# Two transformer blocks on one core: gate pieces moved into the attention units, layers written out, seams reordered

## The edit

Every `Fori` over the two layers becomes a Python loop, so each layer has its own instructions, and the reset of the step counters goes. The start loads the identity apart from the other constants and orders loads, masks and the first weight splits anew. The copy and the split of piece 2 of the next layer move from the end of a layer behind its first transposes; the constants of layer 1 are loaded ahead of the feed-forward of layer 0. In the second block `DURING` gives units 8 to 11 two gate pieces each. They go through bank 3, VectorE copies them out (to `nat` and the arena), and four sigmoids in place follow later. The transposes of the attention outputs begin right behind the last values, their groups are split straight from the bank, and half of those of the windowed heads come after the first branch piece.

```diff
-DURING = [[1, 3, 5], [7, 9, 11], [13, 15, 17], [18], [19], [20], [21, 22]]
+DURING = [[1, 3, 5], [7, 9, 11], [13, 15, 17], [18], [19], [20], [21, 22], [], [23, 24], [25, 26], [27, 28],
+          [29, 30]]
...
-    + [(4 + (p - 23) % 2, f"z{p}") for p in range(23, 31)]
-    + [(4 + p % 2, f"bd{p}") for p in range(4)] + [(4 + p % 2, f"bs{p}") for p in range(4)]
+    + [(p % 2, f"bd{p}") for p in range(4)] + [(4 + p % 2, f"bs{p}") for p in range(4)]
...
-        sig = arena[:, 0:4096].rearrange("p (t c) -> p t c", t=TT)
+        sig_d, sig_s = nat, arena[:, 0:2048].rearrange("p (t c) -> p t c", t=TT)
+        ys = arena[:, 6656:8704].rearrange("p (t c) -> p t c", t=TT)
... SyncE
-            sp.dma_start(cc[:, :], a["cc"]).then_inc(tables_in, 16)
+            sp.dma_start(cc[:, 0:P], a["cc"][:, 0:P]).then_inc(ident_in, 16)
             load(0, 0)
-            sp.dma_start(arena[:, 0:(len(LEVELS) + 1) * P], a["masks"]).then_inc(masks_in, 16)
-            for s in range(1, SLOTS):
-                load(s, s)
+            load(1, 1)
+            sp.dma_start(cc[:, P:CC_W], a["cc"][:, P:CC_W]).then_inc(tables_in, 16)
+            load(2, 2)
+            sp.dma_start(E[:, 0:(len(LEVELS) + 1) * P], a["masks"]).then_inc(masks_in, 16)
...
-            with sp.Fori(0, LAYERS) as l:
+            for l in range(LAYERS):
... TensorE
-            pe.wait_ge(tables_in, 16)
-            with pe.Fori(0, LAYERS) as l:
+            pe.wait_ge(ident_in, 16)
+            for l in range(LAYERS):
...
-                if 12 <= p < 18:
+                if 12 <= p < 18 or p >= P_GATE:
...
                 values(l, u, units[u], pT2, o, ends, u < 8)
-                between()
-            pe.wait_ge(once("arena_free"), 1)
-            for p in range(23, 31):
-                rows_piece(l, p, f"z{p}")
-            pe.wait_ge(once("y_ready"), 1)
-            transposes(l, [f"dT{g}" for g in range(2)], yd)
-            transposes(l, [f"sT{g}" for g in range(4)], nat)
+                if u < 11:
+                    between()
+                else:
+                    wait_emptied(pe, l, "o0_1")
+                    transposes(l, [f"dT{g}" for g in range(2)], yd)
+                    wait_emptied(pe, l, "o1_1")
+            transposes(l, [f"sT{g}" for g in range(2)], ys)
...
+                if i == 0:
+                    pe.wait_ge(once("y_ready"), 1)
+                    transposes(l, ["sT2", "sT3"], ys, first=2)
... ScalarE
+            def first_upper(l, s):
+                upper(piece(l, s), s, l * (PIECES1 // SLOTS) + 1)
...
-                more(nunits, -1)
...
-            act.wait_ge(x_ready, 1)
+            act.wait_ge(x_in, 16)
             norm(0, lambda h, t: None)
-            for s in range(SLOTS):
-                upper(s, s, 1)
-            with act.Fori(0, LAYERS) as l:
-                step[0] = 0
-                act.sem_clear(act_step)
+            for l in range(LAYERS):
                 split_hi(l, [f"hT{g}" for g in range(4)], 0)
+                for s in range(SLOTS) if l == 0 else [2]:
+                    first_upper(l, s)
...
+                if l + 1 < LAYERS:
+                    act.wait_ge(acts_ready, l * acts_per_layer + 12)
+                    load_layer(l + 1)
                 ffn(l, P_FFN, UNITS1)
-                load_layer(1)
                 norm(l * 2 + 2, added(l))
...
-            for p in range(23, 31):
-                wait_piece(act, piece(l, p))
-                ...
-                empty(l, f"z{p}", act.activation(sig[:, :, c0:c0 + CW],
-                                                 src[:, :].rearrange("p (t c) -> p t c", t=TT), ACT.Sigmoid))
-                wait_emptied(act, l, f"z{p}")
-                ahead(l, p)
-            split_hi(l, ["dT0", "dT1"], 4, aux_r)
-            ...
+            turned_r(["dT0", "dT1"], lambda g: aux_r[:, g * 512:(g + 1) * 512], 4)
+            turned_hi(l, ["sT0", "sT1"], 6)
+            for h in range(2):
+                hs = slice(h * 512, h * 512 + 512)
+                wait_emptied(act, l, "z26")
+                act.activation(sig_d[:, :, hs], sig_d[:, :, hs], ACT.Sigmoid).then_inc(once("sigmoid_ready"), 1)
+            turned_hi(l, ["sT2", "sT3"], 8)
+            ... the same two sigmoids for sig_s, behind z30
...
-            split_hi(l, [f"mT{g}" for g in range(4)], 10)
+            turned_hi(l, [f"mT{g}" for g in range(4)], 10)
... VectorE
-                more(nunits, -1)
...
-            dve.sem_inc(x_ready, 1)
-            dve.wait_ge(masks_in, 16)
-            then(dve.tensor_copy(masks[:, :], arena[:, 0:(len(LEVELS) + 1) * P]))
-            dve.wait_ge(tables_in, 16)
             norm_bias(0)
-            for i in range(SLOTS):
-                lower(i, i)
-            with dve.Fori(0, LAYERS) as l:
+            for l in range(LAYERS):
                 norm(l * 2, inc_normed)
                 split(l, [f"hT{g}" for g in range(4)], layer_const("attn_g"), 0)
+                if l == 0:
+                    low(l, 0)
+                    dve.wait_ge(tables_in, 16)
...
+                if l == 0:
+                    low(l, 1)
+                low(l, 2)
                 evac_z(l, 0, "z0")
...
-            dve.wait_ge(layer_in, LAYERS * 48 + 48)
             norm(2 * LAYERS, lambda t, ins: then(ins))
...
             split(l, [f"hT{g}" for g in range(4)], sg_("mix_g"), 0)
+            low(l, 2)
             def take_projection(p):
+                if p >= P_GATE:
+                    dst = sig_d if p < P_GATE + 4 else sig_s
+                    c = (p - P_GATE) % 4 * CW
+                    ins = dve.tensor_copy(dst[:, :, c:c + CW], src[:, :].rearrange("p (t c) -> p t c", t=TT))
...
-            split(l, ["dT0", "dT1"], None, 4, ...)
-            split(l, [f"sT{g}" for g in range(4)], None, 6, at=xs_at)
+            for n, name in enumerate(["dT0", "dT1"]):
+                dve.wait_ge(acts_hi, l * acts_per_layer + 4 + n + 1)
+                empty(l, name, tt(aux_r[:, 1024 + n * 512:1536 + n * 512], src[:, :],
+                                  aux_r[:, n * 512:(n + 1) * 512].bitcast(F32), ALU.subtract))
+            turned_lo(l, ["sT0", "sT1"], 6)
+            turned_lo(l, ["sT2", "sT3"], 8)
...
-            split(l, [f"mT{g}" for g in range(4)], None, 10)
+            turned_lo(l, [f"mT{g}" for g in range(4)], 10)
```

More of the change, by code:

```diff
@@ L102 @@
 PROJ_FIRST = [0, 2, 4, 6, 8, 10, 12, 14, 16]
-DURING = [[1, 3, 5], [7, 9, 11], [13, 15, 17], [18], [19], [20], [21, 22]]
+DURING = [[1, 3, 5], [7, 9, 11], [13, 15, 17], [18], [19], [20], [21, 22], [], [23, 24], [25, 26], [27, 28],
+          [29, 30]]
 PROJ_ORDER = PROJ_FIRST + [p for ps in DURING for p in ps]
 PROJ_AT = {p: n for n, p in enumerate(PROJ_ORDER)}
-assert sorted(PROJ_ORDER) == list(range(P_GATE))
+assert sorted(PROJ_ORDER) == list(range(P_BRD))
 LC_SIZES = dict(attn_g=KC, ffn_g=KC, w_small=KC * (GATES + RANK), pos_k=LP, pos_v=LP, w2_k=2 * HD,
@@ L351, in build_program @@
         acts_hi, acts_ready = sem("acts_hi_ready"), sem("acts_ready")
-        x_ready, rms_ready, normed = sem("x_ready"), sem("rms_ready"), sem("normed_ready")
+        rms_ready, normed = sem("rms_ready"), sem("normed_ready")
         squared, bias_ready = sem("x_half_squared"), sem("rms_bias_ready")
-        x_in, tables_in, masks_in = sem("x_landed"), sem("tables_landed"), sem("masks_landed")
+        x_in, ident_in, tables_in, masks_in = (
+            sem("x_landed"), sem("ident_landed"), sem("tables_landed"), sem("masks_landed"))
         const_in, layer_in = sem("second_constants_landed"), sem("layer_constants_landed")
@@ L639, in cols_piece, with transposes @@
                 return w
-            def transposes(l, names, src, per=2, norm_no=None):
+            def transposes(l, names, src, per=2, norm_no=None, first=0):
                 for g, name in enumerate(names):
@@ L648, in transposes @@
                         for c in range(per):
-                            o = (g * per + c) * P
+                            o = ((g + first) * per + c) * P
                             ins = pe.transpose(out[:, (c * TT + t) * P:(c * TT + t + 1) * P],
@@ L971, in _ @@
             for u in range(12):
-                fills = iter(DURING[u] if u < len(DURING) else [])
+                fills = iter(DURING[u])
                 def between():
@@ L1275, in ffn @@
                     unit(u)
-                more(nunits, -1)
             def load_layer(l):
                 for dst, src in ((lc[:, :], a["lc"]), (w_up[:, :], a["w_up"])):
-                    act.dma_start(dst, src[bass.ds(l, 1)].rearrange("a p n -> (a p) n")).then_inc(layer_in, 16)
-                act.dma_start(lrow[:, :], a["lrow"][bass.ds(l, 1)].broadcast_to([P, R_W])).then_inc(layer_in, 16)
+                    act.dma_start(dst, src[l]).then_inc(layer_in, 16)
+                act.dma_start(lrow[:, :], a["lrow"][l:l + 1, :].broadcast_to([P, R_W])).then_inc(layer_in, 16)
             act.wait_ge(once("eps_ready"), 1)
             load_layer(0)
-            act.wait_ge(x_ready, 1)
```

(75 more changed lines are left out.)

## The program it belongs to

```python
def second_block(x, g_mix, w_in, sinks, w_br_dil, w_br_swa, w_out, ...):
    h = rmsnorm_2(x, g_mix[l])
    proj = h @ w_in[l]
    q_d, k_d, v_d, q_s, k_s, v_s, gate_d, gate_s = split_cols(proj, IN_WIDTHS)
    y_dil = dilated_attention(q_d, k_d, v_d)              # 24 heads, merged to 512 columns
    y_swa = swa_sink_attention(q_s, k_s, v_s, sinks[l])   # 16 heads, 1024 columns
    mixed = (jax.nn.sigmoid(gate_d) * (y_dil @ w_br_dil[l])
             + jax.nn.sigmoid(gate_s) * (y_swa @ w_br_swa[l]))
    x = x + mixed @ w_out[l]
    x = x + hier_moe(rmsnorm_2(x, g_ffn[l]), ...)
```

## The kernel as it stood

| what | value |
|---|---|
| median of three runs | 1967.11 us (1963.32 to 1970.28) |
| the profiled execution | 1969.09 us, span 1967.3 us, mean granted clock 0.929 |
| TensorE busy | 1774.2 us (90%) |
| VectorE busy | 1308.0 us (66%) |
| ScalarE busy | 1048.0 us (53%) |
| share of TensorE in the chain that ended last | 83%; VectorE 9%, issue 4%, ScalarE 3%, DMA 1% |
| one split of a piece (`w_lo`) on VectorE | 2292 ns |
| one copy of a piece (`w_hi`) on ScalarE | 1910 to 1917 ns |

### Profiler output for the unedited kernel

The page is one execution under the profiler, slowest core; times in us unless marked ns, Lnnn a source line. Parts: engine busy times, 40 slices in busy tenths (PEclk is TensorE's granted clock), DMA queues, the critical chain, the costliest instruction groups (busy, mean ns, idle before and its releaser), DMA issues.

```text
span 1967.3 us, 28501 instructions
## 1 busy us (share of the span) xinstructions
PE 1774.2 (90%) x10496; PEld 1570.8 (80%) x10496; DVE 1308.0 (66%) x1443; ACT 1048.0 (53%) x1082; POOL 0.2 (0%) x4
## 2 busy tenths in 40 slices
PE   4979899969887999698988989489999999999997
PEld 3968799959776999598878889378888888888885
DVE  3787444446874554555435256679999999999996
ACT  2345434334363334433324333278888888888885
POOL 0000000000000000000000000000000000000000
PEclk8988899989888999899978689599999999999999
DMA  5232255531331455533311134259888888888884
GB/s 219 95 142 86 69 209 192 180 138 68 126 129 65 174 189 184 180 135 129 129 65 43 44 131 148 80 208 340 329 334 334 335 338 326 336 337 333 332 334 155
DMA packets 53567, 379.81 MB, mean 193 GB/s; under 512 B 6080, under 2 KB 6256, under 8 KB 8176
## 3 DMA queue, kind: packets, MB, share of 16 engines
q1 hardware_dynamic: 52096, 374.78, 51.6%
q10 hardware_dynamic: 1392, 3.97, 0.6%
HBM read 377.68 MB, written 1.05 MB: 193 GB/s over the span
## 4 chain that ended last, share of the span: by engine, by line
PE 83%; DVE 9%; issue 4%; ACT 3%; DMA 1%; DVEq 0%; ACTq 0%; SPq 0%
PE banks L586 22%; PE banks L588 22%; PE banks L587 22%; PE banks L1094 3%; PE banks L707 2%; PE banks L620 2%; PE banks L681 2%; DVE arena L1541 2%; PE banks L693 1%; PE banks L650 1%; PE banks L1112 1%; DVE w_lo L1541 1%; DMA arena<-in_masks 1%; DVE x L1541 1%; ACT arena L1238 1%
## 5 line engine op out<-in xcount | busy, mean ns | idle before, releaser
L1541 DVE TENSOR_TENSOR w_lo<-raw,w_hi 128x2048 fp32r<-128x2048 f32 x293 | 669.5, 2292 | 253.9 <-ACT w_hi L1150 214.9
L1150 ACT ACTIVATE w_hi<-raw 128x2048 fp32r<-128x2048 f32 x138 | 263.4, 1910 | 348.7 <-PE banks L588 321.6
L1473 ACT ACTIVATE w_hi<-raw 128x2048 fp32r<-128x2048 f32 x155 | 295.3, 1917 | 56.4 <-PE banks L588 55.0
L586 PE MATMUL banks<-w_hi,xT_hi 128*128 128x256 f32 (+2 forms) x912 | 303.7, 333 | 12.0 <-DVEq L1635 7.0
L588 PE MATMUL banks<-w_lo,xT_hi 128*128 128x256 f32 (+2 forms) x912 | 299.5, 328 | 0.0
L587 PE MATMUL banks<-w_hi,xT_lo 128*128 128x256 f32 (+2 forms) x896 | 293.4, 327 | 0.0
L586 PE MATMUL banks<-xT_hi,w_hi 128*128 128x256 f32 x968 | 279.6, 289 | 0.5 <-DVE xT_lo L1541 0.5
L587 PE MATMUL banks<-xT_hi,w_lo 128*128 128x256 f32 x968 | 277.5, 287 | 0.0
L588 PE MATMUL banks<-xT_lo,w_hi 128*128 128x256 f32 x968 | 277.2, 286 | 0.0
L586 PEld LDWEIGHTS banks<-w_hi,xT_hi 128*128 128x128 f32 x912 | 177.8, 195 | 27.8 <-issue 8.2
L586 PEld LDWEIGHTS banks<-xT_hi,w_hi 128*128 128x128 f32 x968 | 189.9, 196 | 5.0 <-issue 3.3
(11 more groups left out here) (283 smaller groups left out, 2483.9 us busy)
## 6 DMA issues: line engine op xcount, KB each, us to landing
raw<-in_stream SPq DMA_DIRECT2D x301, 1024.0 KB, 4.8
xT<-in_stream SPq DMA_DIRECT2D x52, 1024.0 KB, 4.8
lc<-in_lc ACTq DMA_DIRECT2D x3, 570.5 KB, 3.9
cc<-in_cc SPq DMA_DIRECT2D x1, 1249.0 KB, 9.1
x<-in_x SPq DMA_DIRECT2D x1, 1024.0 KB, 5.1
out<-nat SPq DMA_DIRECT2D x1, 1024.0 KB, 4.0
lrow<-in_lrow ACTq DMA_DIRECT2D x3, 288.0 KB, 5.4
arena<-in_masks SPq DMA_DIRECT2D x1, 512.0 KB, 13.2
```

What stands on the lines that cost most here:

```text
L586: pe.matmul(out, stat[0], mov[0], start=first, stop=False)
L1150: act.activation(w_hi[:, s, :], raw[:, s, :], ACT.Copy).then_inc(hi_ready, 1)
L1473: act.activation(w_hi[:, j % SLOTS, :], src, ACT.Copy).then_inc(hi_ready, 1)
L1541: return dve.tensor_tensor(out, a_, b_, op)
```

## Timing with the edit

Faster: a run takes 2.4% less time than it did.

The changed kernel took 1920.15 us (median; 1917.24 to 1921.21), the kernel before 1968.27 us in the same rounds: ratio 0.9757, 95% interval 0.9735 to 0.9779. The forecast was 1921 us in a range of 1906 to 1942.

A forecast was written before the change was run, and what follows sets the result against it. The prediction took VectorE to bound the start and TensorE's half clock to slow units 8 to 11; savings of 16 + 11 + 13 + 8 = 48 us gave 1919 us, taken as 1921, range 1906 to 1942.

The forecast's parts named there:

- Start: Start of the kernel: with the order changed, first transposes begin near 10 us instead of 27.11; 16 us saved.
- Layer ends: Both layer ends: moving a weight piece's copy and split saves 4 us twice, 3.14 us of issue goes once; together 11 us.
- Units 8 to 11: Attention units 8 to 11 and gates: two gate pieces per unit give clock about 0.95; about 72 us instead of 85.
- Behind the last unit: After the last gate piece: transposes beginning with the last values, split and sigmoids behind, cut 12 us by some 8 us.
- The strongest case against: Units 8 to 11 and branches: clock stays at half, which eats the other 35 us and ends near 1980 us.

## Review

### Why the prediction was right in sum, and where its terms missed

The kernel went from 1968.3 to 1920.2 us, 48 us, and 48 were forecast. That the sums agree so closely is luck: of the four terms three were too small, by 1, 5.5 and 3 us, and one was wrong, by 9.5 us the other way, and they cancelled.

**The main cause is three gains of about equal weight.** Work left the path at the start (17 us) and at the two layer ends (16.5 us), and TensorE got a higher clock in attention units 8 to 11 (16 us); the stretch behind the last unit takes back 1.5 us net. Undone one at a time, the old start cost 17.9 us, the weight copies and splits at the layer ends 11.1 us, and the gates in a row behind the units 14.3 us. The last figure is a mix, as the gates' shared bank added 5.4 us there and other places took 6.7 us back.

**Start: 16 us forecast, 17 measured.** The step was that nothing but order held the first normalisation: the masks and tables, 8.50 us of waiting, and three weight splits. The first transposes moved from 27.11 to 9.26 us, and with the old start put back they were at 27.38 us and the kernel at 1938.1 us. Weights kept up, as forecast: the rest of layer 0, up to its last feed-forward piece, took 385.1 us against 384.3.

**Layer ends: 11 us forecast, 16.5 measured; the term was mis-sized.** At the end of each layer a copy and a split of a weight piece stood before the sums of x. The prediction counted the copy (1.92 us) and the split (2.3 us) of the weight piece, 4 us twice, and 3 us for the loop. It missed that three of the four sums need only results that TensorE has finished earlier, and that they stood in line behind the split. With the split gone they run under the last matmuls, and the stretch from the last matmul to the last sum fell from 7.3 to 0.9 us at each end. With copy and split put back alone the kernel took 1931.2 us, and the sums stood behind them again. The 3.1 us at the end of layer 0 in which VectorE waited for nothing that the profile shows went as forecast; loading the constants late again did not bring them back, which leaves the turn of the layer loop, though no run had the loop alone.

**Units 8 to 11: 13 us forecast, 16 measured.** The step was that TensorE was slow there, not idle. In the kernel before it was busy 13.19 of 14 us at a granted clock of 0.52, with nothing but plain float32 products and transposes from 1068 to 1109 us; 24 products with the values took 5.38 us. With two gate pieces in each unit the clock was 0.98 and the same products took 2.79 us. TensorE's busy time for units and gates fell from 97.8 to 79.4 us while its idle time rose from 6.4 to 8.7 us. With the gates put behind the units again, the clock there was 0.50 and the products took 5.38 us. The Trainium skill, page "TensorE: Matmul & The Clock Gate", section "Part 1: The HAM clock gate", says that "the default state is throttled, and activity releases the throttle", and that the setting, 1.2 or 2.4 GHz, follows how busy the engine has been. The trace agrees on the two levels (0.50 and 1.00); but 13.19 busy us of 14 stood at the lower level here, so the busy time of a profile did not tell the clock, and the measurement decides.

**Behind the last unit: 8 us forecast, a loss of 1.5 us measured; this step failed.** The prediction took the 12 us around the end of the last gate piece (1153 to 1165 us), with 6.38 us of TensorE's work in them, as a seam between two stages that earlier transposes would cut by 8 us. The size was too large from the start, as TensorE was idle for only 5.6 of the 12 us. And the prediction had looked at TensorE and not at VectorE's order. From the first transposes to the first branch product 10.6 us became only 7.1, because VectorE still did a weight split (2.29 us) before the last attention outputs. With that split moved behind the splits of the first transposed groups TensorE's wait fell from 4.10 to 1.09 us, the clock stayed up, and the kernel took 1914.2 us. And the branch grew from 36.8 to 41.8 us, because its four results alternate between two banks and VectorE emptied the first only behind the split of the late transposed groups, so that TensorE waited 2.82 us before the second piece and ran on at the lower clock; the forecast did not ask who empties what, when. With four banks alone the wait was gone, the branch took 37.3 us, and the kernel 1914.0 us.

**The strongest case against** was that the clock would stay at half with the gates between; it did not (0.98). The forecast read its clock from units that held three pieces each, at 0.97. That two pieces would do did not follow from these: the units that follow them, most with one piece, ran at 0.77, with 59.3 busy us of 67, before and after the change.

### What to carry to other kernels

A stretch in which TensorE is busy can still give time back: read the granted clock beside the busy share, and look for pieces that could be moved into it. Here the units at 0.77 are such a stretch still; no run tried it. When work in front of a chain is removed, count also what stood in line behind it and can now overlap, as the sums did here (6.4 us at a layer end for 4 us of removed work). When a seam is closed for one engine, read the program order of the engine that feeds it and who empties each bank that is used again, for there the gain was lost (3.5 us gained, 5.0 given back).

### What the runs showed of the hardware that was not expected

In the branch a short idle time of TensorE cost more than itself. After the 4.10 us wait the branch's first products ran at the lower clock (the piece took 7.0 us, mean clock 0.75); after a wait of 1.09 us at the same place they ran at the full one (5.2 us, clock 1.00). Moving a split of 2.29 us behind other work took 5.9 us off the kernel's time. The waits of 2.8 us between the two branch pieces were followed by the lower clock too, in the changed kernel at once (0.43 us from matmul to matmul instead of 0.23), with the split moved only some five matmuls later; without that wait, with four banks, the clock stayed at 1.00.
